# Stick-breaking attention: scores, turns, values instead of turns, scores, values in each TensorE step

## The edit

In each step TensorE now issues the scores of unit s ahead of the turns, not between the turns and the values. The waits inside each of the three functions stay as they are, and no other engine's program changes.

```diff
--- before.py
+++ after.py
@@ -650,10 +650,10 @@
         if 0 in groups:
             pe.wait_ge(k.sem("pair0_out"), use + 3)
             pe.wait_ge(k.sem("pair1_out"), use + 3)
+        if s < N_UNITS:
+            scores(s)
         for g in groups:
             turn(g)
-        if s < N_UNITS:
-            scores(s)
         for g in groups:
             values(g)
```

## What the kernel has to compute

```python
def one_block(args):
    q_i, start = args
    z = jnp.einsum('bhqd,bhkd->bhqk', q_i, k).astype(jnp.float32) * scale
    t_pos = start + jnp.arange(Q_BLOCK, dtype=jnp.int32)
    mask = k_pos[None, :] < t_pos[:, None]
    log_fail = jnp.where(mask, jax.nn.log_sigmoid(-z), 0.0)
    suffix = lax.cumsum(log_fail, axis=3, reverse=True) - log_fail
    a = jnp.where(mask, jnp.exp(jax.nn.log_sigmoid(z) + suffix), 0.0)
    return jnp.einsum('bhqk,bhkd->bhqd', a.astype(v.dtype), v)
```

## Where the time went without the edit

| what | value |
|---|---|
| time, median of 3 | 2767.63 us (2766.96 to 2771.29) |
| time of the profiled execution | 2771.31 us |
| its span | 2769.5 us |
| PE busy | 2660.4 us (96%) |
| PE weight loads busy | 2076.5 us (75%) |
| DVE busy | 1231.8 us (44%) |
| ACT busy | 659.3 us (24%) |
| POOL busy | 1203.5 us (43%) |
| mean granted TensorE clock | 0.987 |

### Profiler output for the unedited kernel

The page is one execution under the profiler, slowest core; times in us unless marked ns, Lnnn a source line. Parts: engine busy times, 40 slices in busy tenths (PEclk is TensorE's granted clock), DMA queues, the critical chain, the costliest instruction groups (busy, mean ns, idle before and its releaser), DMA issues.

```text
span 2769.5 us, 52047 instructions
## 1 busy us (share of the span) xinstructions
PE 2660.4 (96%) x21764; PEld 2076.5 (75%) x21764; DVE 1231.8 (44%) x1245; ACT 659.3 (24%) x907; POOL 1203.5 (43%) x1476
## 2 busy tenths in 40 slices
PE   8999999999999999999999999989999999998987
PEld 6666678888888888888888666666777777776775
DVE  7644421223522122212365754442656465544588
ACT  4433320011211000000133334443131313112231
POOL 7433334455555455545686621113223222232465
PEclk9999999999999999999999999999999999999998
DMA  3100001113111111111122200001011111113442
GB/s 131 39 31 31 31 24 53 45 46 114 46 45 47 52 45 53 46 47 51 46 76 84 84 25 18 19 16 63 33 38 45 44 44 36 48 51 123 131 157 99
DMA packets 40761, 156.35 MB, mean 56 GB/s; under 512 B 4640, under 2 KB 5152, under 8 KB 39200
## 3 DMA queue, kind: packets, MB, share of 16 engines
q1 hardware_dynamic: 31392, 110.21, 11.9%
q10 hardware_dynamic: 9216, 43.78, 4.3%
HBM read 133.00 MB, written 20.97 MB: 56 GB/s over the span
## 4 chain that ended last, share of the span: by engine, by line
PE 88%; DVE 6%; ACT 2%; issue 2%; DMA 1%; POOL 0%; DVEq 0%; ACTq 0%; POOLq 0%
PE dps L291 54%; PE dps L308 14%; PE aps L1689 6%; PE aps L1314 2%; PE dps L641 2%; PE dps L632 2%; PE dps L1327 1%; PE aps L619 1%; PE dps L1335 1%; ACT mla_pt L1450 1%; DVE x_res L2524 1%; DVE sumsq L2513 1%; PE aps L1592 1%; PE aps L1848 1%; DVE h_lo L351 1%
## 5 line engine op out<-in xcount | busy, mean ns | idle before, releaser
L2605 POOL TENSOR_TENSOR w_hi<-w_raw,one 128x256 fp32r<-128x256 f32 (+1 forms) x734 | 521.0, 740 | 1542.1 <-PE dps L291 1064.1
L2610 POOL TENSOR_TENSOR w_lo<-w_raw,w_hi 128x256 fp32r<-128x256 f32 (+1 forms) x734 | 684.8, 962 | 1.7
L291 PE MATMUL dps<-h_hi,w_hi 128*128 128x512 f32 x1712 | 544.9, 394 | 22.0 <-POOL w_lo L2610 13.6
L291 PE MATMUL dps<-h_lo,w_hi 128*128 128x512 f32 x1712 | 539.3, 391 | 0.0
L291 PE MATMUL dps<-h_hi,w_lo 128*128 128x512 f32 x1712 | 538.5, 391 | 0.0
L291 PEld LDWEIGHTS dps<-h_hi,w_hi 128*128 128x128 f32 x1712 | 321.5, 189 | 96.0 <-issue 12.0
L291 PEld LDWEIGHTS dps<-h_lo,w_hi 128*128 128x128 f32 x1712 | 323.1, 189 | 67.7 <-issue 0.2
L291 PEld LDWEIGHTS dps<-h_hi,w_lo 128*128 128x128 f32 x1712 | 322.9, 189 | 67.9
L308 PE MATMUL dps<-h_hi,w_hi 128*128 128x512 f32 x528 | 181.7, 416 | 5.3 <-ACT rw_b L2145 2.5
L308 PE MATMUL dps<-h_lo,w_hi 128*128 128x512 f32 x528 | 178.0, 406 | 0.6 <-DVE rw_akt L2057 0.3
L308 PE MATMUL dps<-h_hi,w_lo 128*128 128x512 f32 x528 | 174.3, 408 | 0.8 <-DVE rw_akt L2057 0.8
(11 more groups left out here) (376 smaller groups left out, 3810.5 us busy)
## 6 DMA issues: line engine op xcount, KB each, us to landing
w_raw<-w_stream SPq DMA_DIRECT2D x200, 512.0 KB, 3.3
x_again<-x_t ACTq DMA_DIRECT2D x2, 4096.0 KB, 13.5
gates<-gate_out ACTq DMA_DIRECT2D x16, 512.0 KB, 2.6
tmp<-gates ACTq DMA_DIRECT2D x15, 512.0 KB, 4.2
x_t<-x_res ACTq DMA_DIRECT2D x4, 1024.0 KB, 4.1
out_t<-x_again SPq DMA_DIRECT2D x16, 256.0 KB, 2.0
back<-branches ACTq DMA_DIRECT2D x7, 512.0 KB, 6.5
x_res<-x_t ACTq DMA_DIRECT2D x2, 1536.0 KB, 12.1
```

Source lines behind the costliest of these rows:

```text
L291: mm = k.nc.tensor.matmul(k.dps[0:rows, pair, h * HALF:(h + 1) * HALF], w[:, slot, sub + t, 0:rows], x(t)[:, h * HALF:(h + 1) * HALF], sta ...
L2605: g.tensor_tensor(k.w_hi[:, s, at], k.w_raw[:, s, at], ones, ALU.mult).then_inc(k.sem("w_hi_done"), 1)
L2610: return g.tensor_tensor(k.w_lo[:, s, at], k.w_raw[:, s, at], k.w_hi[:, s, at].bitcast(F32), ALU.subtract)
```

## Forecast, written ahead of the run

It took TensorE to bound the attention, busy 34.59 of 36.10 us in the second pair's steps. Exposed copies would cost 6.0 us a pair, 24 us in four pairs, giving 2791 us, range 2780 to 2804.

## On the chip

New time over old: 1.0117, so slower.

| | before | after |
|---|---|---|
| time, median | 2767.38 us (2766.96 to 2771.29, 4 runs) | 2801.86 us (2798.35 to 2804.19, 4 runs) |
| time of the profiled execution | 2771.31 us | 2798.35 us |
| its span | 2769.5 us | 2796.5 us |
| PE busy | 2660.4 us | 2662.6 us |
| mean granted clock of the profiled execution | 0.987 | 0.987 |

The kernel became slower: the ratio is 1.0117, 95% interval 1.0104 to 1.0130. The work is the same (52047 instructions in both, TensorE busy for 2 us more). The four pairs' steps took 39.88, 40.50, 40.42 and 39.89 us before and 46.73, 46.75, 47.91 and 46.78 us after. That is 27.5 us more, and the spans of the two profiled executions differ by 27.0 us. The loss is in these steps and nowhere else: the stretches between the pairs took 36.0 us each in both, and what lies behind the fourth pair 2405.6 us before and 2404.9 after.

A forecast was written before the change was run, and what follows sets the result against it.

The forecast's parts named there:

- the sum of 24 us: Forecast loss over the four pairs of the attention, at 6.0 us a pair, from TensorE waiting for ScalarE's copy.
- the granted clock: TensorE's clock in the attention, 0.91 in the profile before; more idle time could lower it and cost more, no size given.
- Nothing is then left between turns and values, so the copy is exposed: In attention steps, scores no longer fill TensorE's 0.82 us mid-pair while ScalarE makes sb_at, so TensorE waits for it.
- The loss of a step of eight blocks: In attention, the way from first turn to first value, 1.37 us, is partly covered by turns; gap 0.35 us.
- The sum of 6.0 us a pair: Forecast losses of one attention pair's steps 3 to 11 and 13 to 15 together.
- the six steps with five to eight blocks (6 to 11): Gaps of 0.35 us for eight blocks, 0.47 seven, 0.60 six, 0.73 five; 2.97 us lost a pair.
- step 13: A step of each attention pair, forecast to lose 0.60 us between turns and values.
- steps 14 and 15: Attention steps where the copy already limits; only the small scores it hid are lost, about 0.5 and 0.35 us.
- steps 3 to 5: Early steps of each attention pair, forecast by estimate to lose about 1.55 us.
- Nothing behind it can absorb this: Dense products on TensorE follow the attention steps at once, so the whole 24 us reaches the kernel's time.
- No new wait on the scan: VectorE's scan in the attention, busy 22.05 of 36.10 us, gets no less time, so no new wait was expected.
- The way to the other side: Earlier scores let sigmoid and scan run ahead, removing 1.51 us idle a pair: 6 us, 2761.5 us; chance faster 0.03.

## Looking back

### Why the prediction was right

It said: slower, 2791 us, between 2780 and 2804. Measured were 2801.86 us against 2767.38 before, so 34.5 us of loss where 24 were forecast. The direction and the mechanism were right; the sum of 24 us was short by 10.5, and the measured time lies near the upper end of the range. Of the 10.5 us, 3.5 lie in the pairs' steps (27.5 against 24) and about 7 in the granted clock, which the sum had not priced.

**The main cause.** Between a step's turns and its values lies ScalarE's copy of the turned blocks. TensorE used to make the next scores during that copy. With the scores moved ahead of the turns it waits, 27.8 us in 52 places where it waited 5.2 us in 12. That this wait is the cost in these steps is shown twice. With the moved scores kept but the values taken from the groups turned a step earlier (four copy buffers instead of two), no such wait is left and the kernel takes 2764.77 us, 0.9984 of before. With 22.9 us of useless transposes put into the gaps the time stays at 2802.19 us against 2801.01.

**"Nothing is then left between turns and values, so the copy is exposed": right.** The rows that carried it are a pair that is easy to misread. Before, the weight load waited 36.6 us for the copy and the multiplication only 5.2; only the second is time lost. After the change they are 42.5 and 27.8.

**The loss of a step of eight blocks, forecast 0.35 us: short.** A pair has two such steps, and they lost 0.42 us (3.33 from values to values against 2.91) and 0.52 (3.45 against 2.93). I had read 1.37 us from first turn to first value out of the chain of waits; in the timeline it is 1.44. That is the 0.07 us which every such step lost beyond the forecast. And I took the values themselves as unchanged, while in a step of eight blocks they now run into the second group's copy and take 0.10 us more.

**The sum of 6.0 us a pair: nearly right for one pair.** The second pair lost 6.25 us. Between the starts of values, of a pair's 18 steps the six steps with five to eight blocks (6 to 11) lost 3.46 us (forecast 2.97), step 13 0.51 (0.60), steps 14 and 15 0.61 and 0.40 (0.5 and 0.35), and steps 3 to 5 1.27 (1.55); the last two steps, which have no scores, lost nothing. The other pairs lost 6.85, 7.49 and 6.89 us. That excess goes with the clock. The third pair after spent 10.2 us at 1.2 GHz where the second spent 6.8, and took 47.91 us against 46.75. The first and the fourth pair were 0.6 us shorter than the second in the kernel before, and as long as it after the change. In the kernel before, their slow stretch began while TensorE still waited for VectorE (first pair, 98 to 102 us: clock 0.53, busy for 2.24 us of 4.00), while in the second pair it fell on work (178 to 182 us: clock 0.50, busy for all 4.00).

**"Nothing behind it can absorb this": right.** 27.5 us more in the pairs' steps gave 27.0 us more of span.

**The other 7 us: the granted clock, named as a risk and not priced.** The two profiled executions ran at the same mean clock, 0.987, and there the difference in span was 27.0 us. Over all runs the changed kernel had 0.984 to 0.987 (middle 0.985) and the kernel before 0.987 to 0.989 (middle 0.988). The time goes with it: the kernel before took 2767.14 to 2767.61 us at 0.989 and 2769.73 to 2773.58 at 0.987, the changed kernel 2798.35 at 0.987 and 2802.64 and 2804.19 at 0.984. By an estimate from these, 1.3 to 2 us for each 0.001 of mean clock, the 0.003 between the two middles are 4 to 6 us of the 7. A repeat of the changed kernel shows it in one place: its first pair had a clock of 0.86 instead of 0.93 and took 2.2 us longer. Filling most of the gaps with useless transposes did not bring the clock back (0.984 to 0.986). What makes it lower stays open.

**"No new wait on the scan": right.** In the changed kernel no multiplication waits for VectorE's scan. The weight load of the turns has such a wait that it had not before, 12.2 us over 12 times, but it is covered by matmuls before it. VectorE's own wait for the sigmoid grew from 42.8 to 71.6 us, off the path.

**The way to the other side (2761.5 us through sigmoid and scan running ahead): did not happen.** ScalarE makes a step's copies ahead of its sigmoid, and the copies wait for the turns. Earlier scores give no earlier sigmoid: in a step of eight blocks ScalarE sat idle for 1.26 us before its copies, for the last 0.7 of them with the next scores already made. The pairs' idle time could be had, but by distance: with the values taken one step later the four pairs' steps took 154.8 us against 160.7, 5.9 less, where this way had been priced at 6.

### What to carry to other kernels

Where one engine hands a tile to another and takes it back (turn, copy, multiply), some other work of its own must stand between the two, as long as the round trip less the turns behind the first one: here 1.44 us less 0.13 us a block. Reordering equal work to before the hand-over moves it from where it was free to where it costs. With a whole step of distance, paid for with two more buffers, this order cost nothing; it also removed the waits that the old order still had, 0.16% here. The old order with the same distance was not run.

To see such a cover, compare the wait of the weight load with that of the multiplication. The difference is an upper bound of what the work in between hides, not its price: it was 31.4 us before (36.6 less 5.2), taking the cover away cost 22.6 us of waiting, and 14.7 us of difference (42.5 less 27.8) stayed with nothing in between. The price comes from the way from first turn to first value, less the turns. Look also at which products run at the same time before cutting a piece in two.

### What the runs showed of the hardware

Two products of 64x64 tiles in TensorE's four quarters last as long as all four: 1.01 us for two, 1.03 us for four at 512 columns (masks included with the four). Splitting them two and two, with turns between, doubled their cost: the kernel took 2812.53 us where it took 2801.01 with all four ahead of the turns, 1.56% and 1.12% more than before.

With gaps of 0.34 to 0.78 us in almost every step, TensorE kept its full clock in one execution of the changed kernel and lost it once in another. In the first, the granted clock was 1.00 from 190 to 225 us:

```profile
190.00:225.00 35.00, 28.50 (x425) 18.33 (x419) 18.34 (x12) 18.86 (x33) 0.00 (x0) 1.00 0.06 17
```

In the repeat, the same steps of the first pair ran at 1.00 up to 139.6 us and then at 1.2 GHz, right behind a gap of 0.78 us:

```profile
110.00:139.60 29.60, 24.40 (x364) 15.71 (x364) 16.51 (x10) 17.08 (x30) 0.00 (x0) 1.00 0.01 2
139.60:143.00 3.40, 3.15 (x35) 2.64 (x37) 0.42 (x1) 1.06 (x3) 0.00 (x0) 0.50 0.00 0
```

```profile
139.60 1.12 PE L641 MATMUL dps<-sb_v,sb_at 128*64 128x64 f32 x16 [0.78 <-ACT sb_at L735]
140.66 1.33 PE L632 MATMUL dps<-const,sb_f 128*128 128x128 f32 x5
```

The five turns took 1.33 us there and 0.77 at full clock. The Trainium skill, "TensorE: Matmul & The Clock Gate", section "A second HAM failure mode: psum-queue depth-cycling", tells of a kernel in which micro-idles between groups of matmuls made the clock oscillate. For gaps of this size the repeat agrees once and the first execution does not, so these traces do not settle it.

Each pair's first steps ran at 1.2 GHz for a part, before as after, in a stretch that began during or behind a wait of 2.8 us. It lasted 6.8 us in all four pairs of the kernel before and of the kernel with a step of distance, and 10.2 us or more in three of the eight pairs of the changed kernel's two profiles. But it was 10.2 us also in two of four pairs with most of the gaps filled, and in one of four with half of the scores in the gap, so the gaps alone do not explain it.
